# Low parts of nine weight tiles by an adding DMA, four taps in place of six on TensorE, five chunk buffers

## The diff under test

Four things change together.

- The low parts of tiles 3 to 11 (`DMA_LOW`) are no longer made by VectorE. ScalarE writes the negated high part into `w_lo` (a copy with scale −1), then `w_hi`; POOL issues a DMA that adds `w_raw` to `w_lo`, from SBUF to SBUF. `split_done` waits for that DMA's semaphore.
- TensorE takes the tiles 3 to 10 by `tile_lows_last`: the 32 products with w_hi first, then the 16 with w_lo. Tile 11 stays with `tile`, which takes all three in turn and waits for the low part at its start. `split_done` of tiles 12 and on counts `w_lo_done` without the nine.
- `PE_TAPS` goes from 6 to 4 for each block, so VectorE takes 27 taps in place of 25, and no split stands between them.
- Chunks 16 to 47 are issued by SP among the weight loads and go through five buffers (the two new ones lie where the shorter `diag` ended); POOL issues the nine adds, then the chunks from 48 on, through the three buffers as before, the first three of them when all early chunks have been read.

```diff
-PE_TAPS = (6, 6, 6, 6)
-
-SPLIT_TAPS = ((8, 16), (8, 16), (8, 16), (8, 16))
+PE_TAPS = (4, 4, 4, 4)
...
+DMA_LOW = tuple(range(N_CONV + 3, N_CONV + 12))
...
+EARLY_RING = 5
...
         def split_done(engine, n):
 
-            engine.wait_ge(w_lo_done, n + 1)
+            if n in DMA_LOW:
+                engine.wait_ge(w_hi_done, n + 1)
+                engine.wait_ge(lo_added[n % 2], 16 * (DMA_LOW.index(n) // 2 + 1))
+            else:
+                engine.wait_ge(w_lo_done, n + 1 - len([i for i in DMA_LOW if i < n]))
...
+            load(2)
+            load(3)
+            for c in range(N_FIRST, N_FIRST + EARLY_RING):
+                load_chunk(c)
+            for n in range(4, N_TILES):
+                load(n)
+                for c in range(N_FIRST, N_EARLY - EARLY_RING):
+                    if chunk_tile(c) == n - 2:
+                        load_chunk(c + EARLY_RING)
...
+            for i, n in enumerate(DMA_LOW):
+                pool.wait_ge(w_negated, i + 1)
+                pool.dma_start(w_lo[:, n % 2].bitcast(F32), w_raw[:, n % 2], accum_op=ALU.add).then_inc(lo_added[n % 2], 16)
...
+            def tile_lows_last(n, quarter):
+
+                bank, slot = out_bank(n), n % 2
+                high_done(pe, n)
+                steps = [(m, k) for m in range(2) for k in range(KB)]
+                for i, (m, k) in enumerate(steps):
+                    if i in (6, 12):
+                        quarter()
+                    c = slice(P * m, P * m + P)
+                    for part in (h_hi, h_lo):
+                        nc.tensor.matmul(ps[:, bank, m, :], w_hi[:, slot, k, c], part[:, k, :], start=k == 0 and part is h_hi, stop=False,
+                                         skip_group_check=True)
+                split_done(pe, n)
+                for i, (m, k) in enumerate(steps):
+                    if i == 4:
+                        quarter()
+                    c = slice(P * m, P * m + P)
+                    last = nc.tensor.matmul(ps[:, bank, m, :], w_lo[:, slot, k, c], h_hi[:, k, :], start=False, stop=k == KB - 1,
+                                            skip_group_check=True)
+                last.then_inc(tile_done, 1)
+                quarter(True)
...
+                if n in DMA_LOW:
+                    nc.scalar.activation(w_lo[:, slot], w_raw[:, slot], ACT.Copy, scale=-1.0).then_inc(w_negated, 1)
                 nc.scalar.activation(w_hi[:, slot], w_raw[:, slot], ACT.Copy).then_inc(w_hi_done, 1)
...
-                if j == 0:
-                    split(n + 3, (n + 1) % 2)
                 dve.wait_ge(y_ready, 2 * j + 2)
 
-                t0 = 0
-                for tile, t1 in zip((n + 4, n + 5), SPLIT_TAPS[j]):
-                    convolve(j, t0, t1)
-                    done(tile - 2)
-                    split(tile, tile % 2)
-                    t0 = t1
-                convolve(j, t0, CONV_W - PE_TAPS[j])
+                convolve(j, 0, CONV_W - PE_TAPS[j])
```

More of the change, by code:

```diff
@@ L173, with chunk_tile @@
     _order = _order[1:] + _order[:1]
+def chunk_tile(chunk):
+    c, i = N_FIRST, FIRST_GROUPS
+    for n in range(2, N_CONV_OUT):
+        for q in range(4):
+            if c == MOD_CHUNKS * sum(MOD_SETS[i]):
+                i += 1
+                continue
+            taken = 2 if q == 3 and (c + 1) % MOD_CHUNKS else 1
+            if chunk in range(c, c + taken):
+                return n
+            c += taken
 def raw_slot(n):
     return RAW_SLOT[n]
+DMA_LOW = tuple(range(N_CONV + 3, N_CONV + 12))
 RAW_USE, RAW_BEFORE = [], []
@@ L292, in build_program @@
         mod_chunk = place("mod_chunk", v, CHUNK_RING * 2 * MOD_G, F32)[:, :].rearrange("p (s k c) -> p s k c", s=CHUNK_RING, k=2)
+        early_chunk = [mod_chunk[:, i] for i in range(CHUNK_RING)]
+        early_chunk += [place(f"early_chunk_{i}", var + (16 + 4 * i) * K, 2 * MOD_G, F32)[:, :].rearrange("p (k c) -> p k c", k=2)
+                        for i in range(2, 2 + EARLY_RING - CHUNK_RING)]
         csil = blocks(place("csil", v + 12 * K, KB * PAD_W, F32), PAD_W)
@@ L310, in build_program @@
         diag_at = (0, 2 * max(PE_TAPS[0], PE_TAPS[2]))
-        assert diag_at[1] + 2 * max(PE_TAPS[1], PE_TAPS[3]) <= 40
-        diag = blocks(place("diag", var + 12 * K, 40 * P, F32), P)
+        assert diag_at[1] + 2 * max(PE_TAPS[1], PE_TAPS[3]) <= 24
+        diag = blocks(place("diag", var + 12 * K, 24 * P, F32), P)
         PW = T + 2 * POOL_PAD
@@ L393, in build_program @@
         first_in = [sem(f"first_chunk_loaded_{i}") for i in range(FIRST_RING)]
[L394 removed]
+        chunk_in = [sem(f"mod_chunk_loaded_{i}") for i in range(EARLY_RING)]
+        late_in = [sem(f"late_chunk_loaded_{i}") for i in range(CHUNK_RING)]
+        w_negated, lo_added = sem("w_negated"), [sem(f"w_lo_added_{i}") for i in range(2)]
         w_hi_done, w_lo_done = sem("w_hi_done"), sem("w_lo_done")
@@ L549, in _, with load @@
             sp.dma_start(own_const[:, :], own_in).then_inc(own_in_s, 16)
-            for n in range(2, N_TILES):
+            def load(n):
                 slot, floats = raw_slot(n), tile_floats(n)
@@ L564, in _ @@
             nc.gpsimd.memset(one_col[:, PAD_C:PAD_C + 1], 1.0).then_inc(one_col_done, 1)
-            pool.wait_ge(mods_ready, FIRST_GROUPS)
-            def load(c):
+            for i, n in enumerate(DMA_LOW):
+                pool.wait_ge(w_negated, i + 1)
+                pool.dma_start(w_lo[:, n % 2].bitcast(F32), w_raw[:, n % 2], accum_op=ALU.add).then_inc(lo_added[n % 2], 16)
+            for c in range(N_EARLY, N_CHUNKS):
                 slot = (c - N_FIRST) % CHUNK_RING
@@ L574, in load @@
                     pool.wait_ge(late_step, c - CHUNK_RING - N_EARLY + 1)
[L575 to L581, removed]
+                else:
+                    pool.wait_ge(mod_read, N_EARLY)
+                pool.dma_start(mod_chunk[:, slot], mod_stream[c // MOD_CHUNKS, c % MOD_CHUNKS]).then_inc(late_in[slot], 16)
         @block.tensor
@@ L682, in mod_step @@
                 else:
-                    slot, use = (c - N_FIRST) % CHUNK_RING, (c - N_FIRST) // CHUNK_RING
-                    chunk = mod_chunk[:, slot]
+                    slot, use = (c - N_FIRST) % EARLY_RING, (c - N_FIRST) // EARLY_RING
+                    chunk = early_chunk[slot]
                     pe.wait_ge(chunk_in[slot], 16 * use + 16)
@@ L1561, in split @@
             def split(n, slot):
+                assert n not in DMA_LOW
                 dve.wait_ge(w_hi_done, n + 1)
```

20 lines of the change are left out of this document (15 added, 5 removed).

## The program it belongs to

```python
def _conv_mixer(h, w_in, dw, db, ln_g, ln_b, w_out):
    a, b, g = jnp.split(h @ w_in, 3, axis=-1)
    y = a * jax.nn.sigmoid(b)
    y = lax.conv_general_dilated(          # 31 taps along the tokens, one filter per channel
        y, dw[:, None, :].astype(y.dtype), window_strides=(1,),
        padding=[(CONV_WIDTH // 2, CONV_WIDTH // 2)],
        dimension_numbers=('NWC', 'WIO', 'NWC'),
        feature_group_count=BRANCH) + db
    y = jax.nn.silu(_layernorm(y, ln_g, ln_b)) * jax.nn.silu(g)
    return y @ w_out
```

## The kernel as it stood

| | |
|---|---|
| median of 3 runs | 879.43 us (878.13 to 880.15) |
| the profiled execution | 878.18 us |
| its span, slowest core (core 2) | 876.2 us |
| spans of the eight cores | 866.8 to 876.2 us |
| granted TensorE clock, mean of a core | 0.983 to 0.989 |
| HBM read in the span | 182.13 MB |

### Profiler output for the unedited kernel

The page is one execution under the profiler, slowest core; times in us unless marked ns, Lnnn a source line. Parts: engine busy times, 40 slices in busy tenths (PEclk is TensorE's granted clock), DMA queues, the critical chain, the costliest instruction groups (busy, mean ns, idle before and its releaser), DMA issues.

```text
span 876.2 us, 11552 instructions; the slowest of 8 cores (866.8 to 876.2 us)
## 1 busy us (share of the span) xinstructions
PE 809.5 (92%) x4886; PEld 602.8 (69%) x4886; DVE 476.2 (54%) x673; ACT 253.1 (29%) x381; POOL 43.5 (5%) x87
## 2 busy tenths in 40 slices
PE   4799999999999999999999899999999999987665
PEld 1566565665667888787898679888877876654333
DVE  1549999998886788946669253533343202120001
ACT  4224312310383363423434132332230023021001
POOL 0001010100000100010000010000000000000000
PEclk9899999999999999999999999999999999989998
DMA  9967464634215616484482789774546749999994
GB/s 241 320 216 233 153 178 158 192 102 155 79 49 164 221 49 192 152 266 159 132 253 87 258 279 301 237 255 147 193 150 230 214 163 313 341 349 342 324 341 174
DMA packets 33315, 183.15 MB, mean 209 GB/s; under 512 B 3696, under 2 KB 3952, under 8 KB 18032
## 3 DMA queue, kind: packets, MB, share of 16 engines
q1 hardware_dynamic: 21312, 139.15, 49.1%
q0 software_dynamic: 11520, 41.95, 15.4%
q10 hardware_dynamic: 432, 1.31, 0.4%
HBM read 182.13 MB, written 0.26 MB: 208 GB/s over the span
## 4 chain that ended last, share of the span: by engine, by line
PE 69%; DMA 14%; DVE 9%; ACT 4%; issue 2%; SPq 1%; DVEq 0%; ACTq 0%
PE ps L587 14%; PE ps L589 13%; PE ps L588 13%; DMA w_raw<-w_stream 12%; PE ps L931 10%; PE at_ps L823 5%; PE at_ps L694 3%; DMA y_sb<-mod_stream 2%; PE at_ps L1065 2%; DVE y_sb L1765 1%; DVE mod_acc L1639 1%; PE at_ps L1000 1%; ACT w_hi L1161 1%; DVE w_lo L1564 1%; DVE h_lo L1691 1%
## 5 line engine op out<-in xcount | busy, mean ns | idle before, releaser
L587 PE MATMUL ps<-h_hi,w_hi 128*128 128x512 f32 (+1 forms) x544 | 214.5, 394 | 10.0 <-DVE h_lo L1597 5.6
L588 PE MATMUL ps<-h_lo,w_hi 128*128 128x512 f32 (+1 forms) x544 | 204.5, 376 | 0.0
L589 PE MATMUL ps<-h_hi,w_lo 128*128 128x512 f32 (+1 forms) x544 | 204.5, 376 | 0.0
L587 PEld LDWEIGHTS ps<-h_hi,w_hi 128*128 128x128 f32 x544 | 102.8, 189 | 43.5 <-issue 22.8
L1765 DVE SCALAR_TENSOR_TENSOR y_sb<-ypad,cols,y_sb 128x512 f32<-128x512 f32 x192 | 128.3, 747 | 0.0
L589 PEld LDWEIGHTS ps<-h_hi,w_lo 128*128 128x128 f32 x544 | 102.9, 189 | 19.1
L588 PEld LDWEIGHTS ps<-h_lo,w_hi 128*128 128x128 f32 x544 | 103.1, 189 | 18.1 <-issue 1.7
L931 PE MATMUL ps<-w_raw,h_own 128*64 128x256 f32 x736 | 90.1, 397 | 15.7 <-DMA w_raw<-w_stream 13.7
L931 PEld LDWEIGHTS ps<-w_raw,h_own 128*64 128x64 f32 x736 | 54.1, 142 | 46.2 <-issue 11.0
L1564 DVE TENSOR_TENSOR w_lo<-w_raw,w_hi 128x2048 fp32r<-128x2048 f32 x28 | 64.1, 2288 | 28.5 <-ACT w_hi L1161 28.5
L1427 ACT ACTIVATE y_copy<-ps 128x256 f32<-128x256 f32 x35 | 13.4, 384 | 203.2 <-PE ps L931 203.2
(11 more groups left out here) (239 smaller groups left out, 1049.4 us busy)
## 6 DMA issues: line engine op xcount, KB each, us to landing
w_raw<-w_stream SPq DMA_DIRECT2D x119, 1024.0 KB, 10.5
mod_chunk<-mod_stream POOLq DMA_DIRECT2D x80, 512.0 KB, 6.1
y_sb<-mod_stream SPq DMA_DIRECT2D x8, 512.0 KB, 17.0
gs_sb<-mod_stream SPq DMA_DIRECT2D x8, 512.0 KB, 15.6
w_raw<-w_stream SPq DMA_DIRECT2D x6, 512.0 KB, 22.2
x_sb<-x_t SPq DMA_DIRECT2D x4, 512.0 KB, 9.1
rope<-rope_in ACTq DMA_DIRECT2D x1, 512.0 KB, 8.0
decay<-decay_in ACTq DMA_DIRECT2D x1, 512.0 KB, 8.8
```

The costliest lines, as they stand in the source:

```text
L587: nc.tensor.matmul(out_ap, a_hi, b_hi, start=start, stop=False, skip_group_check=True)
L588: nc.tensor.matmul(out_ap, a_hi, b_lo, start=False, stop=False, skip_group_check=True)
L589: last = nc.tensor.matmul(out_ap, a_lo, b_hi, start=False, stop=stop, skip_group_check=True)
```

## Measured

New time over old: 0.9823, so faster.

| | before | changed |
|---|---|---|
| median of the runs | 879.79 us (6 runs) | 863.61 us (862.65 to 864.42, 6 runs) |
| profiled execution | 878.2 us | 863.25 us |
| its span, slowest core | 876.2 us (core 2) | 861.5 us (core 1) |

The ratio is 0.9823, 95% interval 0.9811 to 0.9836: faster by 15.6 us of the 879.4 shown ahead of the prediction (0.0177 × 879.4), where 13.9 were forecast. The ratios here compare runs in which no part of the chip had a lower granted clock, so a median can stand away from its ratio.

A forecast was written before the change was run, and what follows sets the result against it. TensorE was taken as the bound, VectorE 0.6 us behind. Taps removed, 13.3 us, and the vanished wait, 0.6, sum to 13.9, other terms costing nothing: 879.4 − 13.9 = 865.5 us, range 863.5 to 873.0.

The forecast's parts named there:

- Who bounds: Convolution tiles 2 to 11: TensorE bounds, busy 169.4 of 170.0 us; VectorE arrives 0.6 us after it at the sums.
- TensorE, 13.3 us: Convolution's tap groups: four matmuls fewer a block at 0.833 us each, 3.33 us a block, 13.3 us in four.
- VectorE: Convolution blocks: four more taps, two splits fewer, 38.1 us a block, ending at 219.9 us; TensorE's 0.6 us wait goes.
- ScalarE, nothing: Convolution tiles: nine negated copies of 1.91 us each, 17.2 us in all, ahead of w_hi, make nothing wait.
- The adding DMA's landing: Low parts of tiles 3 to 11: an add lands in 13.4 us, under the 15.9 cover, costing nothing.
- rival 2: Convolution's tile pairs: the adds make the DMA engines the bound, slower than before, 881.5 us; chance 0.09.
- POOL's issues: Descriptor writing in the convolution: nine adds cost POOL some 10 us, spread out; issues under the taps don't stretch.
- The queues and five buffers: Early chunks on SP's queue, issued 14 us ahead, are covered by five buffers; SP's wait for adds costs nothing.
- Carried to the end 1 : 1: From 237 to 876 us: the last weight stream starts earlier with TensorE, so the whole saving survives.
- rival 1: Tiles 3 and 11: adds landing in 16 to 22 us lose 0 to 10 us, 866 to 875 us; chance 0.12.
- VectorE leads: Convolution blocks: VectorE's taps run slower beside the adds; at 4% the saving is 10.9, 868.5 us; chance 0.05.
- Absorbed: Last weight stream starts no earlier, or a late chunk each block returns the 3.3 us: 879.4 us; chance 0.04.

The follow-up runs named there:

- six-tap experiment: The changed kernel with six taps a block on TensorE in place of four, all else kept; 877.1 us, 0.9988 of the kernel before.
- four-tap one: The kernel before with four taps a block on TensorE in place of six and nothing else; 885.79 us, 1.0078 of the kernel before.
- doubled experiment: The changed kernel with each add done twice, the second after the first has landed; 872.4 us, 0.9914 of the kernel before.
- experiment 17: Not a run's label: in "doubled experiment 17 adds" the 17 counts adds; the run is the doubled experiment, 872.4 us.
- three-tap run: The changed kernel with three taps in place of four on TensorE in block 3 alone; 865.39 us, 0.9847 of the kernel before.
- run with four pieces: The changed kernel with each add cut into four 256 KB pieces, each issued when the one before has landed; 874.0 us, 0.9941.

## Looking back

### Why the prediction held, and where it missed

The measured median of 863.61 us lies 0.1 us inside the lower edge of the range, and the saving was 1.7 us larger than forecast. Of the 1.7, 0.7 is found in the next items and the rest is not, so that the time fell just inside and not just outside owes something to luck.

- **Who bounds.** Right. Full TensorE, VectorE just behind it: the six-tap experiment shows that relief of VectorE alone gives 1 us at most, the four-tap one that relief of TensorE alone costs 6.9.
- **TensorE, 13.3 us.** Mis-sized by 0.4. I divided 10.0 us by 12 products; but the first of a group overlaps with what is ahead of it. Two groups give the price: 12 in 10.00 us and 8 in 6.57 make 3.43 / 4 = 0.857 us for each further one, 13.7 us in all. The same shows in ScalarE's starts at the ends of tiles, which came earlier by 3.42, 6.86, 10.29 and 13.72 us, a step at each tap group, and the ruler falls by 13.72 from six taps to four.
- **VectorE.** Right: blocks of 38.12 us (38.1 said), the last sum at 219.9 (219.9 said), the 0.6 us wait gone. The six-tap run, which has no such wait, reads 0.86 us less on the ruler, 0.59 of it the wait; the other 0.27 was not foreseen, and why it goes with the wait is not shown. With 13.72 the 0.86 makes the ruler's 14.6, where 13.9 was forecast. The sums started at 222.2 (222.7 said). The other tight point, block 3, held with 1.2 us (taps at 184.39, ypad done at 183.24), where 1.6 were said.
- **ScalarE, nothing.** Right: nine copies of 1.91 us, and no wait of TensorE for a high part in the stretch.
- **The adding DMA's landing.** Right where it counted: 13.4 us taken, 12.4 the median, 14.2 the longest, under 15.9. The rule from the Trainium skill's "Collectives: The Full Stack", Part 3, of half the rate, would have an add take twice a copy. No run has a plain copy from SBUF to SBUF to set beside it. Beside a read from HBM the queue shows less than twice: the POOL queue's 31.9% of 160 us less three chunks at the old 3.23 us a MB (31.9% of 170 us for 16.78 MB) is 46.0 us for nine adds, 5.1 each, where 1 MB read cost 3.4. That is 1.5 times. In the doubled experiment 17 adds take 54.4% of 160 us, 5.1 each as well.
- **The share of the DMA engines.** Missed, and by my own numbers. I said about 0.75 for a pair of tiles, while rival 2 worked with 20.8 + 2 × 6.2 = 33.2 of 35.2 us, 0.94. Measured: 0.88 from 131 to 164.5 us. The sum did not rest on it.
- **POOL's issues.** Nine of 851 to 1026 ns, 8 us, 10 said. The lock that the Trainium skill describes ("SBUF — State Buffer", the two sides) did not appear: all nine ran beside a busy VectorE, eight took 851 to 875 ns, and the longest is POOL's first issue; with chunks issued ahead of it, it takes 0.89 us like the others there. But the rule is for VectorE in a two-port mode, and no row here says in which mode the taps run, so the prediction's step from the rule to longer issues was not put to a test.
- **The queues and five buffers.** Right in the change, and tested: another queue changes nothing, three buffers cost 9.3 us. "Nothing" for SP's wait on the add hid a tight place, though: in the change the load of tile 5 is issued at 81.86 us (83 said) and ScalarE takes it at 93.46, as soon as tile 3 is done. A later add would have made it late, as the doubled adds did.
- **Carried to the end 1 : 1.** Right to about 1 us. The ruler gives 14.6, the slowest cores' spans 14.7, the mean of the eight spans 14.5, the profiled executions 14.9, and the ratio 15.6 with an interval of 14.4 to 16.6. On the way single cores stray by more (core 1: 14.0 at 452 us, 12.6 at 571, 13.6 at the end; core 2: 13.9, 16.1, 16.2), as the loads that they share land in another order. What lies between 14.6 and 15.6 is not settled.
- **The rivals.** Late adds: not in the change, but made real by three experiments. An add of 22.7 us cost 10.4, near the 10 that rival 1 has for 22, but not by its way: it had tiles 3 and 11 wait and nothing else, while here tiles 5 and 7 wait too, and the clock falls. Full engines: false. VectorE leads: no, it has 2.3 us to spare (219.9 against 222.2). Absorbed: no.

### What to carry to other kernels

When two engines are both full, take each half of a change by itself in thought: here one half is worth 1 us at most and the other costs 7, and only both together give 15.6. Price an asynchronous step by when its result is due, not by its bytes: the same add cost nothing when due 9 us into a tile, 3.9 us when due at its start, and 10.4 when split in four. Ask also what its landing sets free: a late add here held back the load of the tile two further on. Then look for the feeder that the new pace needs, here two more chunk buffers, without which more than half of the gain is lost.

### What was not expected of the hardware

- Of eight waits of TensorE at one place (one a core), six, of 1.8 to 3.4 us, cost 1.5 to 2.8 us more than themselves, and the granted clock is at 0.50 behind them: some 3 us behind one of 3.3, some 5 behind one of 4.4. The waits of 1.5 and 2.1 us cost 0.1 more.
- An accumulating DMA from one SBUF tile to another, 1 MB of f32, takes 5.1 us of the 16 engines, 1.5 times a load from HBM, and lands in 7.2 to 14.2 us beside other traffic; a quarter of it takes a third of the time at the median.
- The granted clock can sit at 0.81 through the whole convolution on most cores of a chip: 156.6 us become 178.9.
- The wait for the attention's first weights was 6.7 to 8.3 us in the three-tap run, whose cores stood within 1.8 us of each other at the subtraction of the mean, and 5.0 to 6.5 in the run with four pieces, whose cores stood 11.8 us apart. That cores in step disturb each other's loads would fit, but it is not shown: in the six-tap run the cores also stood within 1.8 us, and the wait was 5.4 to 8.0.
